# Third seven-product block and a fourth paired body in the projection stage of a hybrid decoder layer

## Chip, cores and metric

The kernel runs on one core of one Trainium2 chip. The metric is device time in microseconds of one execution. Engines are called PE (TensorE), DVE (VectorE), ACT (ScalarE), POOL (GpSimd) and SP (SyncE, which here only issues DMAs).

## What is computed

One layer of a decoder trunk on 256 tokens of width 2048, in float32. Shortened:

```python
h = _rmsnorm(x, norm_g[l])
qa, ka, va, za, qb, kb, vb, zb, fb, qm, zm, gl = _split_cols(h @ w_in[l], IN_WIDTHS)
oa = _dilated_mixture(qa, ka, va, rel_bias)           # 12 heads of 128, q and k normed
ob = _forgetting_attention(qb, kb, vb, log_f)         # 8 heads of 128, q and k normed
om = _memory_attention(qm, km, vm)                    # 4 heads of 256, k and v from mem
ua = (oa * silu(za)) @ w_proj_a;  ub = (ob * silu(zb)) @ w_proj_b;  um = (om * silu(zm)) @ w_proj_m
g = sigmoid(gl.reshape(B, S, 3, D_MODEL) + b_gate)
x = x + (g[:, :, 0] * ua + g[:, :, 1] * ub + g[:, :, 2] * um) @ w_out
```

## The kernel before

Nearly all the work is matrix products of the 256 tokens (two token halves of 128) with weights that stream from DRAM in loads of 1 MB: four k tiles of 128 rows by 512 columns. A weight is used in two parts: ACT copies it to a high part (`w_hi`, lines 752 and 996), DVE subtracts that from the weight for a low part (`w_lo`, lines 1177 and 1569), and PE makes three passes, tokens high by weight high, tokens high by weight low, tokens low by weight high. A *unit* is two k tiles of one 512-column chunk: 2 k tiles, 2 token halves, 3 passes, 12 matmuls of 512 columns (here a *chunk unit*). Raw weights lie in a ring of four loads; the parts lie in rings of four units, so ACT may start the high part of unit s only when PE has finished unit s-4 (`unit_used`), and SP may issue load i only when DVE has finished with load i-4 (`lo_done`).

A *body* g makes one head group: eight units each of q, k, v and z columns, 32 units. Bodies 0 to 6 are: 0 (dilated), 1 and 2 (memory), 3 and 4 (dilated), 5 and 6 (forgetting). In a body the attention of the group before is worked off beside the weight units, in fixed unit numbers that stand at the head of the file: scores at unit 1 on PE, softmax at 3 to 9, products with the values at 14 (17 for a memory group), output gating on DVE at 17 and 18 (20 and 21), its turn at 19 (22). Turning (transposing) takes a trip through DRAM: DVE transposes 32x32 blocks, SP writes four DMAs of 128 KB (`spread`, line 525), waits for them and reads 512 KB back (`gather`, line 529). The output's trip stands at loads 13 and 14 (`oz_turn`), the query's at 11 and 12, the key's after load 15.

Then follow the merge (gates and projections, four chunks of columns) and the output projection.

A *paired* body (4, 5 and 6, `FIRST_PAIRED = GROUPS - 3`) takes v and z columns together behind its 16 units of q and k: 2 k tiles by 2 token halves by 2 chunks are eight products, which a *block* makes with seven (a Strassen-like scheme, `block_unit` at line 2015). A block has four quarter units of 1, 2, 2 and 2 products, so 3, 6, 6 and 6 matmuls instead of 24. It needs sums of weights (`weight_sums`, line 1517: one DVE operation of 1024 elements, line 1541, a unit ahead of the block, and two of 512, lines 1549 and 1551, in its first unit) and sums of tokens (`sum_tokens`, line 1485), which are made once per half of the k tiles and split high and low. Half 0 serves blocks 0 and 1, half 1 serves blocks 2 and 3. The plan string `VALUES` gives the order behind unit 16: `0` and `1` are chunk units of v and z, `s` is a block. The products are folded together behind the last block (`values_copied` at 856, `values_folded` at 1571). The merge's plan `GATES` has four blocks in each pair, at "0s0s00s1s111".

In each engine's program the work of one unit is: weight sums, then the unit's own high or low part, then what stands beside it. PE takes units in order and waits for `hi_done` before a unit's first pass and `lo_done` before its second.

Of the kernel before, what the change touches and what calls it, by code (L numbers as in the profile page):

```python
# [68 lines left out]
LAST_M = M_GROUPS  # L69
# [31 lines left out]
U_TOKEN_SUMS = (7, 28)  # L101
U_Z_TAKE, U_Z_TANH, U_Z_GATE = (3, 4), (5, 6), (7, 8)
U_PRODUCTS, U_PAIRED_KSPLIT, U_PAIRED_BIAS = (34, 35), 33, 33
# [15 lines left out]
class Plan:  # L119
# [38 lines left out]
    def starts(self, s):  # L158
        first = {}
        for i, (kind, at, q, ld) in enumerate(self.units):  # L160
            for bank in (((2, 4), (3, 8))[at] if kind == "c" else ((1,), (2, 3), (5, 7), (4, 6))[q]):
# [10 lines left out]
VALUES = Plan("000000s11s1111", (("c", 0, 4), ("c", 0, 8), ("c", 0, 12), ("s", 0, 0), ("c", 1, 4), ("s", 0, 2), ("c", 1, 8),  # L172
                                 ("c", 1, 12)), 0, 7, ())
FIRST_OUT = NCH
FIRST_PAIRED = GROUPS - 3
# [36 lines left out]
def paired(g):  # L212

    return isinstance(g, int) and g >= FIRST_PAIRED

# [38 lines left out]
def hybrid_block(nc, x, mem, norm_g, mem_norm_g, w_in, b_forget, b_gate, rel_bias,  # L254
# [208 lines left out]
    with block as block:  # L463
# [3 lines left out]
        def _(sp):  # L467
# [87 lines left out]
            def oz_turn(a, i):  # L555

                if i == L_OZT:
                    sp.wait_ge(oz_turned, a + 1)
                    spread(turn_dram[2], oz_squares, oz_out)
                if i == L_OZT + 1:  # L560
                    sp.wait_ge(oz_out, 64 * a + 64)
                    gather(part(3 * 1024, 1024), turn_dram[2], oz_in)
# [169 lines left out]
        def _(act):  # L732
# [160 lines left out]
            def scale_q(kind, g):  # L893
# [8 lines left out]
                if fixed(g, LAST_M + 1):  # L902
                    act.wait_ge(ts_lo, 1)
# [35 lines left out]
            def split_late(g, s):  # L939
                if s == U_QSPLIT:  # L940
                    act.wait_ge(q_scaled, g + 1)
                    if not fixed(g, 0):
                        act.wait_ge(scores_done, 2 * g)
                    act.activation((first_q if fixed(g, 0) else late_q)[0], part(512, 512), ACT.Copy)\
                       .then_inc(mq_hi, 1)
                if s == (U_PAIRED_KSPLIT if paired(g) else U_KSPLIT):
                    act.wait_ge(kT_in, 16 * g + 16)
                    act.activation((first_k if fixed(g, 0) else late_k)[0], part(1024, 1024), ACT.Copy).then_inc(mk_hi, 1)
# [14 lines left out]
            def attention(kind, a, k0, s):  # L963
# [6 lines left out]
                later = 2 if kind == "m" else 0  # L970
                if s - later in U_SPLIT:
                    split_oz(k0, a, U_SPLIT.index(s - later))
# [25 lines left out]
            def token_sums_hi(i):  # L998

                act.wait_ge(token_sum, 6 * i + 6)  # L1000
                if i == 0:
                    act.wait_ge(unit_used, BODY_AT[LAST_M + 1])
# [6 lines left out]
            def body(kind, g, b, lc, attn):  # L1009

                u0 = BODY_AT[g]
                for s in range(PAIRED_U if paired(g) else BODY_U):
# [13 lines left out]
                    if fixed(g, LAST_M + 1) and s == U_TOKEN_SUMS[0] + 1:  # L1026
                        token_sums_hi(0)
# [11 lines left out]
                    if s == U_SCALE:  # L1039
                        scale_q(kind, g)  # L1040
# [48 lines left out]
            def merge_first(attn):  # L1089
                for s in range(MERGE_U):  # L1090
# [13 lines left out]
                    if s == U_TOKEN_SUMS[1] + 4:  # L1104
                        token_sums_hi(1)
# [60 lines left out]
        def _(dve):  # L1166
# [156 lines left out]
            def attention(kind, a, k0, s):  # L1323
# [15 lines left out]
                later = 2 if kind == "m" else 0  # L1339
                if s - later in U_SPLIT:  # L1340
                    split_oz(k0, a, U_SPLIT.index(s - later))
# [4 lines left out]
            def split_late(g, s):  # L1346
                if s == U_QSPLIT:
# [137 lines left out]
            def sum_tokens(i):  # L1485

                h = i % 2
                if i:
                    dve.wait_ge(scores_done, 2 * GROUPS)
                else:  # L1490
                    dve.wait_ge(mq_lo, LAST_M + 1)
# [25 lines left out]
            def weight_sums(n, s):  # L1517
# [3 lines left out]
                if s + 1 in plan.at:  # L1521
# [9 lines left out]
                    elif n == 1:  # L1531
                        dve.wait_ge(ts_lo, 2)
# [75 lines left out]
            def body(kind, g, attn, b=None):  # L1608
                u0 = BODY_AT[g]
                for s in range(PAIRED_U if paired(g) else BODY_U):  # L1610
# [21 lines left out]
                    if fixed(g, LAST_M + 1):  # L1632
                        if s == U_TOKEN_SUMS[0]:
                            sum_tokens(0)
                        if s == U_TOKEN_SUMS[0] + 2:
                            token_sums_lo(0)
                    if fixed(g, 1):
                        beside_second(s)
                    for w in range(2):
# [5 lines left out]
                        if s == U_TURN[w]:  # L1645
# [73 lines left out]
            def merge_first(attn):  # L1719
                u0, c = m0, c0  # L1720
                for s in range(MERGE_U):
# [10 lines left out]
                    if s == U_TOKEN_SUMS[1]:  # L1732
                        sum_tokens(1)
                    if s == U_TOKEN_SUMS[1] + 5:
                        token_sums_lo(1)
# [102 lines left out]
        def _(pe):  # L1838
# [227 lines left out]
            def values_pair(g, s):  # L2066
# [5 lines left out]
                if s == VALUES.at[0]:  # L2072
                    pe.wait_ge(ts_lo, 1)
# [131 lines left out]
```

## Time and profile before

| | |
|---|---|
| median of 3 runs | 1154.65 us (1154.52 to 1155.37) |
| profiled execution, device time | 1155.13 us |
| its span, first to last instruction | 1153.3 us |
| PE busy | 1146.0 us, 5235 matmuls |
| PE weight loads busy | 953.2 us |
| DVE busy | 875.6 us |
| ACT busy | 594.0 us |
| DMA | 276.12 MB, mean 239 GB/s |

Rows below come from this one profiled execution. Times in them are microseconds from the start of the span; "L1569" is a line of the kernel. A matmul's recorded length is longer than its distance to the next, since matmuls are pipelined: the distance between starts is what one costs.

### The profile page before, as it was taken

The numbers are of one execution on the slowest core, as the hardware profiler recorded it, in microseconds if no ns is written. First come the engines' busy times: TensorE is split into PE (matmuls) and PEld (weight loads), VectorE is DVE, ScalarE is ACT, GpSimd is POOL, SyncE is SP. The second block draws the span as 40 slices with busy tenths as digits, with TensorE's granted clock in tenths as the row PEclk, the third lists the DMA queues.
The fourth block names the chain that finished last, engine by engine and source line by source line (L and its number), as shares of the span: only waits on it lengthen the run. The fifth ranks groups of instructions, "written<-read, shape, count | busy, mean of one in ns | idle before, by whom it ended". The sixth has DMA issues, their size and how long they took to land.

```text
span 1153.3 us, 13866 instructions
## 1 busy us (share of the span) xinstructions
PE 1146.0 (99%) x5235; PEld 953.2 (83%) x5235; DVE 875.6 (76%) x1112; ACT 594.0 (51%) x736; POOL 44.3 (4%) x37
## 2 busy tenths in 40 slices
PE   8999999999999999999999999999999999999998
PEld 7788888888888888888888888888888888888887
DVE  6776587577667569778877865789769858988997
ACT  6565445445545536645645553545535545554643
POOL 1110000000010000000000000000000000000000
PEclk9999999999999999999999999999999999999999
DMA  9998789658576687777778886754865775485872
GB/s 335 312 284 307 253 268 334 210 194 292 175 263 229 236 261 234 244 256 221 263 245 264 265 252 212 228 170 161 292 208 183 248 254 175 158 287 183 274 245 101
DMA packets 148049, 276.12 MB, mean 239 GB/s; under 512 B 9805, under 2 KB 33029, under 8 KB 147984
## 3 DMA queue, kind: packets, MB, share of 16 engines
q1 hardware_dynamic: 135904, 258.31, 67.1%
q10 hardware_dynamic: 11600, 16.87, 5.0%
q8 instruction: 41, 0.67, 0.2%
q14 instruction: 24, 0.20, 0.0%
q0 software_dynamic: 480, 0.07, 0.0%
HBM read 251.34 MB, written 26.24 MB: 241 GB/s over the span
## 4 chain that ended last, share of the span: by engine, by line
PE 99%; DMA 0%; DVE 0%; issue 0%
PE acc L1865 22%; PE acc L1869 22%; PE acc L1873 22%; PE acc L2060 5%; PE acc L2056 5%; PE acc L2062 5%; PE side L2031 2%; PE side L2028 2%; PE side L2033 2%; PE acc L2031 1%; PE acc L2028 1%; PE acc L2033 1%; PE side L2060 1%; PE side L2062 1%; PE side L2056 1%; PE side L1907 1%
## 5 line engine op out<-in xcount | busy, mean ns | idle before, releaser
L1177 DVE TENSOR_TENSOR w_lo<-w_raw,w_hi 128x1024 fp32r<-128x1024 f32 x213 | 258.9, 1220 | 149.0 <-ACT w_hi L752 148.4
L752 ACT ACTIVATE w_hi<-w_raw 128x1024 fp32r<-128x1024 f32 x213 | 224.9, 1059 | 237.7 <-PE acc L1873 210.6
L1569 DVE TENSOR_TENSOR w_lo<-w_raw,w_hi 128x1024 fp32r<-128x1024 f32 x170 | 206.5, 1219 | 60.5 <-ACT w_hi L996 60.1
L996 ACT ACTIVATE w_hi<-w_raw 128x1024 fp32r<-128x1024 f32 x170 | 178.8, 1057 | 136.2 <-PE acc L1873 101.6
L1865 PE MATMUL acc<-w_hi,hT_hi 128*128 128x512 f32 x764 | 205.7, 391 | 0.0
L1869 PE MATMUL acc<-w_lo,hT_hi 128*128 128x512 f32 x764 | 204.3, 389 | 0.0
L1873 PE MATMUL acc<-w_hi,hT_lo 128*128 128x512 f32 x764 | 204.2, 389 | 0.0
L1869 PEld LDWEIGHTS acc<-w_lo,hT_hi 128*128 128x128 f32 x764 | 143.4, 188 | 30.0
L1873 PEld LDWEIGHTS acc<-w_hi,hT_lo 128*128 128x128 f32 x764 | 143.4, 188 | 29.9
L1865 PEld LDWEIGHTS acc<-w_hi,hT_hi 128*128 128x128 f32 x764 | 142.1, 188 | 29.4 <-issue 0.9
L996 ACT ACTIVATE w_hi<-group 128x1024 fp32r<-128x1024 f32 x48 | 51.0, 1062 | 70.2 <-PE acc L2062 58.3
L1569 DVE TENSOR_TENSOR w_lo<-group,w_hi 128x1024 fp32r<-128x1024 f32 x48 | 58.0, 1220 | 11.2 <-ACT w_hi L996 11.2
L2060 PE MATMUL acc<-w_lo,hT_hi 128*128 128x512 f32 x216 | 60.7, 389 | 0.0
L2056 PE MATMUL acc<-w_hi,hT_hi 128*128 128x512 f32 x216 | 60.7, 389 | 0.0
L2062 PE MATMUL acc<-w_hi,hT_lo 128*128 128x512 f32 x216 | 60.7, 389 | 0.0
L1865 PE MATMUL acc<-w_hi,ozT_hi 128*128 128x512 f32 x224 | 59.9, 389 | 0.0
L1869 PE MATMUL acc<-w_lo,ozT_hi 128*128 128x512 f32 x224 | 59.9, 389 | 0.0
L1873 PE MATMUL acc<-w_hi,ozT_lo 128*128 128x512 f32 x224 | 59.9, 389 | 0.0
L1873 PEld LDWEIGHTS acc<-w_hi,ozT_lo 128*128 128x128 f32 x224 | 42.0, 188 | 8.7
L1865 PEld LDWEIGHTS acc<-w_hi,ozT_hi 128*128 128x128 f32 x224 | 42.0, 188 | 8.7
L1869 PEld LDWEIGHTS acc<-w_lo,ozT_hi 128*128 128x128 f32 x224 | 42.1, 188 | 8.7
L2062 PEld LDWEIGHTS acc<-w_hi,hT_lo 128*128 128x128 f32 x216 | 40.5, 188 | 8.4
(286 smaller groups left out, 1485.7 us busy)
## 6 DMA issues: line engine op xcount, KB each, us to landing
w_raw<-in_w_in_dram SPq DMA_DIRECT2D x124, 1024.0 KB, 6.0
w_raw<-in_w_in_dram SPq DMA_DIRECT2D x39, 512.0 KB, 4.9
w_raw<-in_w_mem_kv_dram SPq DMA_DIRECT2D x16, 1024.0 KB, 5.7
w_raw<-in_w_proj_a_dram SPq DMA_DIRECT2D x12, 1024.0 KB, 7.5
w_raw<-in_w_proj_m_dram SPq DMA_DIRECT2D x8, 1024.0 KB, 8.2
w_raw<-in_w_proj_b_dram SPq DMA_DIRECT2D x8, 1024.0 KB, 5.0
w_raw<-in_w_out_dram SPq DMA_DIRECT2D x16, 512.0 KB, 5.0
w_raw<-in_w_out_dram SPq DMA_DIRECT2D x8, 1024.0 KB, 6.5
```

Source lines behind the costliest of these rows:

```text
L752: act.activation(whi[:, ring(u0, s)], raw[:, slot, UK * (s % 2):UK * (s % 2) + UK], ACT.Copy)\
L996: act.activation(whi[:, at], source, ACT.Copy).then_inc(hi_done, 1)
L1177: dve.tensor_tensor(wlo[:, ring(u0, s)], raw[:, (l0 + s // 2) % RING, UK * (s % 2):UK * (s % 2) + UK], whi[:, ring(u0, s)].bitcast(F32), A ...
L1569: dve.tensor_tensor(wlo[:, at], source, whi[:, at].bitcast(F32), ALU.subtract).then_inc(lo_done, 1)
L1865: pe.matmul(banks[t][:], x_pair[0][:, k + j, toks[t]], whi[:, at, j], start=first and j == 0, stop=False)
L1869: pe.matmul(banks[t][:], x_pair[0][:, k + j, toks[t]], wlo[:, at, j], start=False, stop=False)
L1873: o = pe.matmul(banks[t][:], x_pair[1][:, k + j, toks[t]], whi[:, at, j], start=False, stop=last and j == UK - 1)
L2028: pe.matmul(bank[:], a[0], whi[:, slot, i], start=names[i] in plan.starts(s), stop=False)
L2031: pe.matmul(bank[:], a[0], wlo[:, slot, i], start=False, stop=False)
L2056: pe.matmul(banks[t][:], x_pair[0][:, k + j, toks[t]], whi[:, slot, j], start=j == 0 and names[t] in plan.starts(s), stop=False)
L2060: pe.matmul(banks[t][:], x_pair[0][:, k + j, toks[t]], wlo[:, slot, j], start=False, stop=False)
L2062: o = pe.matmul(banks[t][:], x_pair[1][:, k + j, toks[t]], whi[:, slot, j], start=False, stop=j == UK - 1 and last)
```

## The change

It makes body 3 a paired body too, gives each paired body three blocks instead of two (the string goes from "000000s11s1111" to "0000s10s1s111", the first block from unit 22 to unit 20, a paired body from 36 to 38 units, of which ten instead of twelve behind unit 16 are chunk units), and with this orders the loads anew. Since the third block uses token sums of half 1, both halves are now made in body 3, at units 4 and 10, instead of at unit 7 of body 3 and unit 28 of the merge. In paired bodies query scaling moves from unit 22 to 24, the query's split from 24 to 27, the key's turn from 23 to 25, the output's splits from 26 and 27 to 30 and 33, the key's split from 33 to 35, folding from 34 and 35 to 36 and 37, the bias request from 33 to 37. The output's trip through DRAM stands wholly at load 12.

```diff
-U_TOKEN_SUMS = (7, 28)
+U_TOKEN_SUMS = (4, 10)
-U_PRODUCTS, U_PAIRED_KSPLIT, U_PAIRED_BIAS = (34, 35), 33, 33
+U_PRODUCTS, U_PAIRED_KSPLIT, U_PAIRED_BIAS = (36, 37), 35, 37
+U_PAIRED_SCALE, U_PAIRED_QSPLIT, U_PAIRED_TURN, U_PAIRED_SPLIT = 24, 27, (15, 25), (30, 33)
+L_PAIRED_OZT = (12, 12)
...
-VALUES = Plan("000000s11s1111", (("c", 0, 4), ("c", 0, 8), ("c", 0, 12), ("s", 0, 0), ("c", 1, 4), ("s", 0, 2), ("c", 1, 8),
-                                 ("c", 1, 12)), 0, 7, ())
+VALUES = Plan("0000s10s1s111", (("c", 0, 8), ("b", 0, 6), ("s", 0, 0), ("c", 0, 12), ("s", 0, 2), ("c", 1, 8), ("s", 0, 4),
+                                ("c", 1, 12)), 0, 5, ())
-FIRST_PAIRED = GROUPS - 3
+FIRST_PAIRED = LAST_M + 1
...
+def oz_split_at(kind, a):
+
+    later = 2 if kind == "m" else 0
+    return U_PAIRED_SPLIT if FIRST_PAIRED <= a + 1 < GROUPS else tuple(s + later for s in U_SPLIT)
...
             def oz_turn(a, i):
 
-                if i == L_OZT:
+                write, read = L_PAIRED_OZT if FIRST_PAIRED <= a + 1 < GROUPS else (L_OZT, L_OZT + 1)
+                if i == write:
                     sp.wait_ge(oz_turned, a + 1)
                     spread(turn_dram[2], oz_squares, oz_out)
-                if i == L_OZT + 1:
+                if i == read:
                     sp.wait_ge(oz_out, 64 * a + 64)
                     gather(part(3 * 1024, 1024), turn_dram[2], oz_in)
...
                 if fixed(g, LAST_M + 1):
-                    act.wait_ge(ts_lo, 1)
+                    act.wait_ge(ts_lo, 2)
...
             def split_late(g, s):
-                if s == U_QSPLIT:
+                if s == (U_PAIRED_QSPLIT if paired(g) else U_QSPLIT):
...
-                    if s == U_SCALE:
+                    if s == (U_PAIRED_SCALE if paired(g) else U_SCALE):
                         scale_q(kind, g)
...
-                if i:
-                    dve.wait_ge(scores_done, 2 * GROUPS)
-                else:
-                    dve.wait_ge(mq_lo, LAST_M + 1)
+                dve.wait_ge(mq_lo, LAST_M + 1)
...
-                        if s == U_TURN[w]:
+                        if s == (U_PAIRED_TURN if paired(g) else U_TURN)[w]:
                             turn(g, 2 * g + w, w)
...
                 if s == VALUES.at[0]:
-                    pe.wait_ge(ts_lo, 1)
+                    pe.wait_ge(ts_lo, 2)
                     pe.wait_ge(oz_done, 2 * g)
```

## Rows read from the trace of the kernel before

**Rows 1.** The page: busy time by engine, clock by slice, chain that ended last.
```profile
PE 1146.0 (99%) x5235; PEld 953.2 (83%) x5235; DVE 875.6 (76%) x1112; ACT 594.0 (51%) x736; POOL 44.3 (4%) x37
...
PEclk9999999999999999999999999999999999999999
...
PE 99%; DMA 0%; DVE 0%; issue 0%
```

**Rows 2.** Timeline, PE, body 6: start, length, line, operation, count.
```profile
624.50 1.07 PE L2056 MATMUL acc<-w_hi,hT_hi 128*128 128x512 f32 x4
...
629.94 0.39 PE L2028 MATMUL side<-w_hi,hT_hi 128*128 128x512 f32 x1
...
634.70 1.07 PE L2056 MATMUL acc<-w_hi,hT_hi 128*128 128x512 f32 x4
```

**Rows 3.** Timeline, DVE, body 5, end of the second block.
```profile
545.68 0.68 DVE L1321 TENSOR_TENSOR ozT_lo<-group,ozT_hi 128x512 fp32r<-128x512 f32 x1
546.28 0.68 DVE L1549 TENSOR_TENSOR group<-w_raw,group 128x512 f32<-128x512 f32 x1
...
547.61 0.68 DVE L1563 TENSOR_TENSOR w_lo<-w_raw,w_hi 128x512 fp32r<-128x512 f32 x1
548.21 1.22 DVE L1569 TENSOR_TENSOR w_lo<-w_raw,w_hi 128x1024 fp32r<-128x1024 f32 x1
549.35 1.22 DVE L1569 TENSOR_TENSOR w_lo<-group,w_hi 128x1024 fp32r<-128x1024 f32 x1
```

**Rows 4.** Timeline, DVE, body 6: key turn, last quarter of the first block.
```profile
626.98 1.24 DVE L1230 STREAM_TRANSPOSE group<-group 128x1024 f32<-128x1024 f32 x1
...
631.28 1.23 DVE L1569 TENSOR_TENSOR w_lo<-group,w_hi 128x1024 fp32r<-128x1024 f32 x1 [0.89 <-ACT w_hi L996]
```

**Rows 5.** Timeline, PE, output projection, where PE waited once.
```profile
1111.23 0.39 PE L2056 MATMUL acc<-w_hi,mT_hi 128*128 128x512 f32 x1
1111.64 0.50 PE L2060 MATMUL side<-w_lo,mT_hi 128*128 128x512 f32 x1
1111.98 0.39 PE L2060 MATMUL acc<-w_lo,mT_hi 128*128 128x512 f32 x1
```

**Rows 6.** Timeline, DVE, the same place.
```profile
1110.37 1.22 DVE L1569 TENSOR_TENSOR w_lo<-w_raw,w_hi 128x1024 fp32r<-128x1024 f32 x1
```

**Rows 7.** Timeline, DVE, body 3, low half of unit 23.
```profile
352.46 1.22 DVE L1177 TENSOR_TENSOR w_lo<-w_raw,w_hi 128x1024 fp32r<-128x1024 f32 x1
```

**Rows 8.** Timeline, PE, body 3, start of unit 20.
```profile
350.90 1.07 PE L1865 MATMUL acc<-w_hi,hT_hi 128*128 128x512 f32 x4
```

**Rows 9.** Timeline, SP's DMA queue, body 3.
```profile
355.95 0.34 SPq L529 DMA_DIRECT2D group<-turned_oz  x1
356.34 0.44 SPq L472 DMA_DIRECT2D w_raw<-in_w_in_dram  x1
356.82 3.22 SPq L525 DMA_DIRECT2D turned_k<-group  x4
365.94 0.34 SPq L529 DMA_DIRECT2D group<-turned_k  x1
```

**Rows 10.** DMA issues, KB, median landing; in flight at 796.1, 796.5, 353.6, 356.3.
```profile
w_raw<-in_w_in_dram SPq DMA_DIRECT2D x1, 1024.0 KB, 5.1
...
w_raw<-in_w_in_dram SPq DMA_DIRECT2D x2, 1024.0 KB, 6.2
...
w_raw<-in_w_in_dram SPq DMA_DIRECT2D x1, 1024.0 KB, 6.9
...
w_raw<-in_w_in_dram SPq DMA_DIRECT2D x1, 1024.0 KB, 8.2
```

**Rows 11.** Timeline, ACT, body 3, the key's split.
```profile
371.42 1.06 ACT L948 ACTIVATE mT_hi<-group 128x1024 fp32r<-128x1024 f32 x1 [2.36 <-DMA group<-turned_k]
```

**Rows 12.** Groups by line and shape, DVE: the token sums.
```profile
L1501 DVE TENSOR_TENSOR group<-hT_hi,hT_lo 128x512 f32<-128x512 f32 x4 | 2.6, 683 | 0.0
```

**Rows 13.** Windows, body 3, units 4 to 15: us, busy PE, PEld, DVE, ACT, POOL.
```profile
304.50:337.10 32.60, 32.60 (x145) 27.02 (x144) 25.30 (x31) 15.78 (x16) 2.54 (x1) 1.00 0.75 242
```

More of the change, by code:

```diff
@@ L969, in attention @@
                     act.activation(split_p[0], part(5120, 1024), ACT.Copy).then_inc(mp_hi, 1)
-                later = 2 if kind == "m" else 0
-                if s - later in U_SPLIT:
-                    split_oz(k0, a, U_SPLIT.index(s - later))
+                if s in oz_split_at(kind, a):
+                    split_oz(k0, a, oz_split_at(kind, a).index(s))
             def hi_pair(n, s):
@@ L1000, in token_sums_hi @@
                 act.wait_ge(token_sum, 6 * i + 6)
-                if i == 0:
+                if i < 2:
                     act.wait_ge(unit_used, BODY_AT[LAST_M + 1])
@@ L1025, in body @@
                         attention(*attn, s)
-                    if fixed(g, LAST_M + 1) and s == U_TOKEN_SUMS[0] + 1:
-                        token_sums_hi(0)
+                    if fixed(g, LAST_M + 1) and s - 1 in U_TOKEN_SUMS:
+                        token_sums_hi(U_TOKEN_SUMS.index(s - 1))
                     if fixed(g, 2) and s == 0:
@@ L1103, in merge_first @@
                         gate_bias(1, slice(CW, 2 * CW))
-                    if s == U_TOKEN_SUMS[1] + 4:
-                        token_sums_hi(1)
             def copy_first_product(n):
@@ L1338, in attention @@
                     turn_oz(a)
-                later = 2 if kind == "m" else 0
-                if s - later in U_SPLIT:
-                    split_oz(k0, a, U_SPLIT.index(s - later))
+                if s in oz_split_at(kind, a):
+                    split_oz(k0, a, oz_split_at(kind, a).index(s))
             def low(pair, src):
@@ L1346, in split_late @@
             def split_late(g, s):
-                if s == U_QSPLIT:
+                if s == (U_PAIRED_QSPLIT if paired(g) else U_QSPLIT):
                     dve.wait_ge(mq_hi, g + 1)
@@ L1531, in weight_sums @@
                     elif n == 1:
-                        dve.wait_ge(ts_lo, 2)
+                        dve.wait_ge(scores_done, 2 * GROUPS)
                     elif n < FIRST_OUT:
@@ L1632, in body @@
                     if fixed(g, LAST_M + 1):
[L1633 to L1636, printed above, removed]
+                        if s in U_TOKEN_SUMS:
+                            sum_tokens(U_TOKEN_SUMS.index(s))
+                        if s - 2 in U_TOKEN_SUMS:
+                            token_sums_lo(U_TOKEN_SUMS.index(s - 2))
                     if fixed(g, 1):
@@ L1731, in merge_first @@
                                 gate_in(0, i, t, acc[i % 2][t])
[L1732 to L1735, printed above, removed]
                     if s in (30, 31):
```

## The prediction

> **What bounds the kernel now.** I read the page first: PE is busy for 99% of the span, the clock row shows full speed in every slice, and the chain that ended last is PE for 99% of its length [rows 1]. Busy time alone doesn't say that PE works at its pace, so I went to PE's timeline in body 6. Two chunk units, 24 matmuls, start at 624.50 and end where the block begins at 629.94: 5.44 us, 0.2267 us a matmul. The block, 21 matmuls, takes 4.76 us: 0.2267 again [rows 2]. There is no gap to win; only fewer matmuls, or a gap that appears, can move the time. So the question has two parts: how many matmuls go, and whether VectorE (DVE), which must make the low half of each weight unit before PE's second pass, keeps up. In body 5 DVE's rows stand one behind the other with no idle time at the end of the second block [rows 3].
>
> **Matmuls removed.** A chunk unit is 12 matmuls; a block is 3+6+6+6 = 21 and takes the place of two chunk units, 24. The old plan has 12 chunk units and 2 blocks, 186; the new one has 10 and 3, 183. Bodies 4, 5 and 6 lose 3 each. Body 3 goes from 192 in its second half to 183 and loses 9. Together 18, times 0.2267: **4.08 us** less [rows 2]. Loads are 16 a body before and after, 1 MB each.
>
> **What DVE has to do for it.** Prices, start to start where DVE is never idle [rows 3]: 1.14 for a 128x1024 operation (548.21 to 549.35), 0.60 for one of 512 (545.68 to 546.28), 1.33 for the two dependent weight sums (546.28 to 547.61). A key turn costs about the same as a 1024 operation, 1.16 (it lasts 1.24 against 1.23 [rows 4]). Each block therefore costs DVE 1.14+1.33+0.60+3x1.14 = 6.49 while PE needs 4.76 for it; a chunk unit costs 1.14 against PE's 2.72. The missing 1.73 a block has to come out of DVE's lead. That lead is set anew in every block, since the high half of a unit can only start when PE has left the unit four before: in body 6 the low half of the block's last quarter starts at 631.28, after a wait, 1.34 after PE's start of the block at 629.94 [rows 2, 4].
>
> Take PE's start of the new first block (unit 20) as zero. DVE starts the last quarter at 1.34 and, by the order of the new code, then has up to the low half of unit 34: ten more 1024 operations before it (low halves of 24, 25, 27, 28, 29, 30, 32, 33 and weight sums ahead of units 26 and 31), with the first one eleven, 12.5; five of 512 (26, 31, the query split at 27, the output splits at 30 and 33), 3.0; two pairs of sums, 2.65; the key turn at 25, 1.16; and 1.22 until the last one ends. That is 20.5, so it ends at 21.9. PE wants it for its second pass on unit 34 after 21+24+21+12+17 = 95 matmuls, 21.5. DVE is **0.36 us late**. Counted the same way for unit 32 it is 0.20 late, but those waits are not additional: DVE's end at unit 34 decides. Before, the second block lay behind two chunk units and nothing followed it closely.
>
> What a wait costs over its lateness is seen near the end of the kernel, where PE did wait once for DVE: the low half ended at 1111.59 [rows 6], the matmul due at 1111.46 is on record at 1111.64 and the next one comes 0.34 later instead of 0.23 [rows 5]. So 0.05 to react and 0.11 for a weight load that nothing hides, and I take 0.18 in all. A body of kind 4, 5 or 6 loses 0.36+0.18 = **0.55 us**, three of them 1.65. Behind unit 34 the same sum for the key split and the two folding steps ends just short of PE's needs, so I add nothing.
>
> **Body 3** has more in the same place. Its memory attention is taken out two or three units later, and DVE turns its output at unit 22, between the low halves of the block. In the trace the low half of unit 23 begins at 352.46, 1.56 after PE's unit 20 at 350.90 [rows 7, 8]. That is 0.22 more: 0.58 late, 0.75 with the wait's own cost. Then the queue of SyncE. In the new order the output's round trip stands at load 12, ahead of load 13: its writes are issued and its read follows at 355.95 [rows 9], 5.05 on my clock, and the loads 13, 14 (in two halves) and 15 go out behind it, at 5.4 to 6.8. Load 14 carries the third block, and DVE wants it after seven operations of 1024, the turn, two of 512 and one pair of sums, at 1.56+11.6 = 13.2. A single 1 MB load landed in 5.1; issued 0.4 behind another it took about 7.3 (6.2 is the mean of the two) [rows 10], so 2.7 for each MB that queues. Bound from below: as the pair, both in 0.4+7.3 = 7.7 after the first issue, at 5.4+7.7 = 13.1, nothing late. Bound from above: in this very place two such loads behind the same read took 6.9 and 8.2 [rows 10]; with 8.2 for load 13 and 2.9 more for load 14 it lands at 16.5, 3.3 late. The read in front is 0.5 MB in small rows, so I take a value near the middle, 1.5. Body 3 loses 0.75+1.5 = **2.25 us** (0.75 to 4.1).
>
> [...]
>
> **Moved at no cost.** The second token sum goes from the merge to body 3: six operations, each at most 0.68 [rows 12], and a split of 1.22 [rows 3], 5.3 at the most. DVE is idle for 7.3 of the 32.6 us of units 4 to 15 there [rows 13], which covers it; in the merge its going frees only DVE, which PE didn't wait for. Both token-sum waits of PE at unit 20 are met eight units earlier. PE's waits for the key's chunk move to units 21 and 24, while DVE takes that chunk at 21 and 22, three units ahead of PE. Scaling and query split move on ScalarE, which has idle time in each unit. The bias request goes to the last unit; its consumer, unit 3 of the next body, is three chunk units (8.2 us) behind it at the least, and a late bias would first use up DVE's lead there. In bodies 4 to 6 the output's round trip sits between loads 12 and 13 and ends before load 13 is due. The key's write and read queue behind load 15, as before; in body 3 of the trace they took from 356.82 to beyond 371 and ScalarE stood 2.36 us for them [rows 9, 11]. Unit 35 is where that now ends, and there is about 2 us of slack for it.
>
> **Sum.** -4.08 + 1.65 + 2.25 = -0.2 on the profiled execution's 1155.13, which is 0.5 over the median of 1154.65. On the median's scale: **1154.5**.
>
> **Rivals.** (a) DVE never gets late: small errors of 0.02 a step in a chain of 20 would be enough, and the merge's pairs already run four blocks each with PE at 99%. Then the whole saving stands, 1154.65-4.08 = 1150.6. Against it: those pairs have nothing but weight work between the blocks, here five other operations. Chance 0.12. (b) Only body 3's load is on time: losses 2.4, 1153.0; this is inside the forecast. (c) Slower: the key's round trip. If it lands more than 2 us later than I reckon, ScalarE, which needs it at unit 35 ahead of the high half of unit 36, stops in all four bodies; with body 3's 2.36 as the idle time [rows 11] less half of it in slack, 1 to 1.2 each on top of my sum, 1154.5+4 = 1158.5. For it: three loads go out within 2.5 us just ahead of it. Against: the split stands two units later than before. 0.14. (d) The plan does not cut what it says, and the matmul count stays at 5235: 1154.7 or above; 0.02.
>
> **Chances.** My forecast with its bounds (losses between 2.4 and 6.5, so 1153.0 to 1157.0) has 0.72; (a) 0.12, (c) 0.14, (d) 0.02. The range reaches to 1151.3 and 1157.0, for a stall smaller than reckoned is the commoner miss. A measurement of this kernel can tell about 0.2%, 2.3 us: faster means under 1152.3. (a) and a part of the forecast's low end give 0.23, slower 0.14, same 0.63.
>
> **What would show it.** The page must count 18 matmuls fewer, 5217. PE's second pass at units 32 to 34 of bodies 4 to 6 should wait about half a microsecond on DVE's low half, and DVE should have no idle time from unit 23 to there. In body 3 the weight sum ahead of unit 31 should wait for its load, 1 to 2 us. If PE shows no gap at these places, my chain of DVE prices is wrong and (a) holds; gaps at unit 36 with ScalarE waiting for the turned key mean (c).

## The result and the profile after

| | before | after |
|---|---|---|
| median of 21 runs each, us | 1154.88 | 1157.20 |
| lowest to highest, us | 1154.27 to 1157.03 | 1156.15 to 1159.09 |
| ratio after / before | | 1.0020 (95% interval 1.0014 to 1.0026) |
| profiled execution: span, own time, us | 1153.3, 1155.13 | 1155.5, 1157.44 |

The change costs 2.3 us. The forecast was 1154.5 us, with a range up to 1157.0; the median of 1157.20 lies 0.2 above that range. The page of the kernel after has these lines in answer to [rows 1] (busy us, share of the span, instructions; granted clock in 40 slices; the chain that ended last):

```profile
PE 1146.0 (99%) x5217; PEld 948.6 (82%) x5217; DVE 901.8 (78%) x1148; ACT 604.7 (52%) x751; POOL 42.5 (4%) x37
...
PEclk9999999999999999999999999999999999999999
...
PE 93%; DVE 5%; DMA 1%; issue 0%; SPq 0%; ACT 0%; DVEq 0%; ACTq 0%
```

The 18 matmuls are gone, the clock stands at full speed as before, and still PE is busy for the same 1146.0 us. A matmul is recorded for 0.39 us where one starts every 0.23, so a start that is up to 0.16 late leaves no gap in the busy time, and the matmuls that waited are on record with 0.49 or 0.50 (rows below). The chain of waits tells more here: it was PE for 99% and is now PE for 93%, with VectorE (DVE) in 5% of it and transfers in 1%.

To find where the time went I took the start of every body on PE's timeline. The starts of bodies 3, 4 and 5 before (start us, length, line, operation):

```profile
290.69 0.39 PE L1865 MATMUL acc<-w_hi,hT_hi 128*128 128x512 f32 x1
...
383.54 0.39 PE L1865 MATMUL acc<-w_hi,hT_hi 128*128 128x512 f32 x1
...
474.28 0.39 PE L1865 MATMUL acc<-w_hi,hT_hi 128*128 128x512 f32 x1
```

And after, the same view:

```profile
291.07 0.39 PE L1863 MATMUL acc<-w_hi,hT_hi 128*128 128x512 f32 x1
...
385.57 0.39 PE L1863 MATMUL acc<-w_hi,hT_hi 128*128 128x512 f32 x1
...
476.37 0.39 PE L1863 MATMUL acc<-w_hi,hT_hi 128*128 128x512 f32 x1
```

Body 3 took 92.85 us and takes 94.50. It has 9 matmuls less, 9 x 0.2267 = 2.04, so it loses 1.65 + 2.04 = **3.69 us**. Body 4 went from 90.74 to 90.80 with 3 matmuls less (0.68) and loses **0.73** (the unrounded starts give 0.73, these 0.74). The same subtraction gives 0.77 and 0.73 for bodies 5 and 6, nothing for bodies 0 to 2, and -0.13 from there to the end. The start of the execution adds 0.38, which differs from one execution to the next (below). Together 3.69 + 2.23 - 0.13 + 0.38 = 6.2, against the 4.08 saved: +2.1, the difference of the two spans within 0.1. Below, "loss" always means this: a body's length, less its length before, plus the matmuls it saves.

**Bodies 4 to 6.** PE's timeline of body 4: the start of unit 20, and the third block (units 31 to 34), with the weight load (PEld) of its last low half:

```profile
445.04 0.39 PE L2026 MATMUL side<-w_hi,hT_hi 128*128 128x512 f32 x1
...
462.71 0.39 PE L2026 MATMUL side<-w_hi,hT_hi 128*128 128x512 f32 x1
463.15 0.49 PE L2029 MATMUL side<-w_lo,hT_hi 128*128 128x512 f32 x1
463.49 0.39 PE L2031 MATMUL side<-w_hi,hT_lo 128*128 128x512 f32 x1
...
463.95 0.40 PE L2026 MATMUL acc<-w_hi,mT_hi 128*128 128x512 f32 x1
464.29 0.50 PE L2029 MATMUL acc<-w_lo,hT_hi 128*128 128x512 f32 x1
464.63 0.40 PE L2029 MATMUL acc<-w_lo,mT_hi 128*128 128x512 f32 x1
...
467.16 0.19 PEld L2029 LDWEIGHTS acc<-w_lo,hT_hi 128*128 128x128 f32 x1 [0.24 <-DVE w_lo L1571]
467.18 0.48 PE L2029 MATMUL acc<-w_lo,hT_hi 128*128 128x512 f32 x1
467.50 0.39 PE L2029 MATMUL side<-w_lo,mT_hi 128*128 128x512 f32 x1
```

And DVE there, in its own timeline:

```profile
446.38 1.23 DVE L1571 TENSOR_TENSOR w_lo<-group,w_hi 128x1024 fp32r<-128x1024 f32 x1 [0.83 <-ACT w_hi L1004]
447.52 1.22 DVE L1571 TENSOR_TENSOR w_lo<-w_raw,w_hi 128x1024 fp32r<-128x1024 f32 x1
...
455.72 2.35 DVE L1571 TENSOR_TENSOR w_lo<-group,w_hi 128x1024 fp32r<-128x1024 f32 x2
458.20 1.23 DVE L1543 TENSOR_TENSOR group<-w_raw 128x1024 f32<-128x1024 f32 x1
...
460.48 0.69 DVE L1327 TENSOR_TENSOR ozT_lo<-group,ozT_hi 128x512 fp32r<-128x512 f32 x1
...
465.28 0.68 DVE L1327 TENSOR_TENSOR ozT_lo<-group,ozT_hi 128x512 fp32r<-128x512 f32 x1
465.88 1.22 DVE L1571 TENSOR_TENSOR w_lo<-group,w_hi 128x1024 fp32r<-128x1024 f32 x1
```

DVE waits for another engine once, before the last quarter of the first block at 446.38, and then for none up to unit 34 and past it. PE's steps where a low half (w_lo) is wanted are 0.44 and 0.34 (unit 31), then 0.34 and 0.34 (unit 32), then 0.32 (unit 34), in place of 0.23. So far this is the mechanism that the prediction describes.

Its sum can be checked on these rows. From PE's start of unit 20 at 445.04 to the last quarter's low half at 446.38 it is 1.34, as reckoned. The low half of unit 34 ends at 465.88+1.22 = 467.10, 20.7 after 446.38 where 20.5 had been reckoned. So it ends 22.06 behind the start of unit 20, and PE wanted it at 21.54 (95 matmuls): it is 0.52 to 0.53 late, not 0.36. The missing 0.2 is one term. The weight sum at 458.20 stands right behind the low half of unit 29, and the code makes it wait for the end of that one (`lo_done`): it starts 0.13 after the end (455.72+2.35 = 458.07), where an operation that waits for nothing starts 0.09 before the recorded end of the last one (446.38 to 447.52, recorded as 1.23). It was priced at 1.14 and costs 1.35.

**Body 3.** Here it is something else. DVE's timeline of body 3 after:

```profile
343.39 1.23 DVE L1543 TENSOR_TENSOR group<-w_raw 128x1024 f32<-128x1024 f32 x1 [6.04 <-PE side L1921]
...
350.84 0.88 DVE L1312 SCALAR_TENSOR_TENSOR group<-side,rden,group 128x256 f32<-128x256 f32 x2
...
353.41 1.25 DVE L1321 STREAM_TRANSPOSE group<-group 128x1024 f32<-128x1024 f32 x1
...
355.20 1.22 DVE L1571 TENSOR_TENSOR w_lo<-group,w_hi 128x1024 fp32r<-128x1024 f32 x1
...
367.41 1.23 DVE L1543 TENSOR_TENSOR group<-w_raw 128x1024 f32<-128x1024 f32 x1 [0.51 <-DMA w_raw<-in_w_in_dram]
```

Line 1543 is the first weight sum of the block. It is issued at unit 19, one unit ahead of the block, and it writes into the part of the group's memory that holds the values. So it waits for the products of probabilities and values, `pv_done`. In a group of kind "ab" they stand at unit 14. In a memory group, and body 3 handles one, `M_LATER` puts them at unit 17. DVE stands still for 6.04 us, and the low half of unit 19, the statistics, both output gates and the output's turn queue behind the waiting instruction. Before, body 3 had no block and so no weight sum: DVE made the low half, the statistics and the first gate from 338.99 to 343.46 with no idle time between them, and turned the output at 350.67. Now it turns it at 353.41. PE's side of it:

```profile
351.82 0.47 PE L2026 MATMUL side<-w_hi,hT_hi 128*128 128x512 f32 x1 [0.38 <-issue]
...
355.55 0.39 PE L2026 MATMUL side<-w_hi,mT_hi 128*128 128x512 f32 x1
356.48 0.50 PE L2029 MATMUL acc<-w_lo,hT_hi 128*128 128x512 f32 x1 [0.55 <-DVE w_lo L1571]
...
369.83 0.50 PE L2058 MATMUL acc<-w_lo,hT_hi 128*128 128x512 f32 x1 [0.54 <-DVE w_lo L1571]
```

PE begins unit 20 about half a microsecond late, since it waits there for the gated output (the second gate ends at 350.84+0.88 = 351.72), and is then stopped at unit 23 (355.55 to 356.48), in the second block, at unit 30 (0.54 of idle time at 369.83) and in the third block. SyncE's queue moves with it: the turned output is written at 354.69 and read at 358.28, where it was 351.94 and 355.95 before.

```profile
354.69 1.77 SPq L533 DMA_DIRECT2D turned_oz<-group  x4
358.28 0.34 SPq L537 DMA_DIRECT2D group<-turned_oz  x1
358.66 0.43 SPq L480 DMA_DIRECT2D w_raw<-in_w_in_dram  x1
359.14 0.51 SPq L606 DMA_DIRECT2D w_raw<-in_w_in_dram  x1
```

The 3.69 us can be added up in the same way as for body 4. The low half of unit 34 ends 24.50 behind PE's start of unit 20, 2.43 later than in body 4: 2.05 of it since the low half of unit 23 comes 3.39 behind unit 20 and not 1.34, and 0.38 for the load. With the 0.54 by which PE starts unit 20 late and the 0.73 of the other bodies it makes 3.70.

### The profile page after: what moved, and what is told of

It is laid out like the page before. It is cut to its first block, busy times and chain, and to the rows that moved or that the text cites. A ratio compares the mean times of both kernels' runs of the same rounds, so it can differ in the third digit from the quotient of the medians.

```text
span 1155.5 us, 13931 instructions
## 1 busy us (share of the span) xinstructions
PE 1146.0 (99%) x5217; PEld 948.6 (82%) x5217; DVE 901.8 (78%) x1148; ACT 604.7 (52%) x751; POOL 42.5 (4%) x37
## 4 chain that ended last, share of the span: by engine, by line
PE 93%; DVE 5%; DMA 1%; issue 0%; SPq 0%; ACT 0%; DVEq 0%; ACTq 0%
PE acc L1863 21%; PE acc L1867 21%; PE acc L1871 21%; PE acc L2054 5%; PE acc L2058 5%; PE acc L2060 5%; DVE w_lo L1571 2%; PE side L2029 2%; PE side L2031 2%; PE side L2026 2%; PE acc L2029 1%; PE acc L2031 1%; PE acc L2026 1%; PE side L2058 1%; PE side L2060 1%; PE side L2054 1%
## 5 line engine op out<-in xcount | busy, mean ns | idle before, releaser
L1183 DVE TENSOR_TENSOR w_lo<-w_raw,w_hi 128x1024 fp32r<-128x1024 f32 x197 | 238.8, 1220 | 121.8 <-ACT w_hi L761 121.5
L761 ACT ACTIVATE w_hi<-w_raw 128x1024 fp32r<-128x1024 f32 x197 | 207.3, 1058 | 204.7 <-PE acc L1871 195.0
L1571 DVE TENSOR_TENSOR w_lo<-w_raw,w_hi 128x1024 fp32r<-128x1024 f32 x180 | 218.9, 1220 | 59.2 <-ACT w_hi L1004 59.0
L1004 ACT ACTIVATE w_hi<-w_raw 128x1024 fp32r<-128x1024 f32 x180 | 189.3, 1057 | 143.9 <-PE acc L1871 107.8
L1863 PE MATMUL acc<-w_hi,hT_hi 128*128 128x512 f32 x700 | 188.6, 391 | 0.0
L1867 PE MATMUL acc<-w_lo,hT_hi 128*128 128x512 f32 x700 | 187.2, 389 | 0.0
L1871 PE MATMUL acc<-w_hi,hT_lo 128*128 128x512 f32 x700 | 187.1, 389 | 0.0
L1867 PEld LDWEIGHTS acc<-w_lo,hT_hi 128*128 128x128 f32 x700 | 131.4, 188 | 27.5
L1871 PEld LDWEIGHTS acc<-w_hi,hT_lo 128*128 128x128 f32 x700 | 131.4, 188 | 27.4
L1863 PEld LDWEIGHTS acc<-w_hi,hT_hi 128*128 128x128 f32 x700 | 130.1, 188 | 27.0 <-issue 0.9
L1004 ACT ACTIVATE w_hi<-group 128x1024 fp32r<-128x1024 f32 x60 | 63.7, 1062 | 82.2 <-PE acc L2060 65.0
L1571 DVE TENSOR_TENSOR w_lo<-group,w_hi 128x1024 fp32r<-128x1024 f32 x60 | 72.3, 1220 | 10.0 <-ACT w_hi L1004 10.0
L2058 PE MATMUL acc<-w_lo,hT_hi 128*128 128x512 f32 x232 | 65.1, 390 | 0.5 <-DVE w_lo L1571 0.5
L2054 PE MATMUL acc<-w_hi,hT_hi 128*128 128x512 f32 x232 | 65.0, 389 | 0.0
L2060 PE MATMUL acc<-w_hi,hT_lo 128*128 128x512 f32 x232 | 64.9, 389 | 0.0
L2058 PEld LDWEIGHTS acc<-w_lo,hT_hi 128*128 128x128 f32 x232 | 43.5, 188 | 10.0 <-DVE w_lo L1571 1.0
L2060 PEld LDWEIGHTS acc<-w_hi,hT_lo 128*128 128x128 f32 x232 | 43.5, 188 | 9.1
L2054 PEld LDWEIGHTS acc<-w_hi,hT_hi 128*128 128x128 f32 x232 | 43.5, 188 | 9.1
```

Source lines behind the costliest of these rows:

```text
L761: act.activation(whi[:, ring(u0, s)], raw[:, slot, UK * (s % 2):UK * (s % 2) + UK], ACT.Copy)\
L1004: act.activation(whi[:, at], source, ACT.Copy).then_inc(hi_done, 1)
L1183: dve.tensor_tensor(wlo[:, ring(u0, s)], raw[:, (l0 + s // 2) % RING, UK * (s % 2):UK * (s % 2) + UK], whi[:, ring(u0, s)].bitcast(F32), A ...
L1571: dve.tensor_tensor(wlo[:, at], source, whi[:, at].bitcast(F32), ALU.subtract).then_inc(lo_done, 1)
L1863: pe.matmul(banks[t][:], x_pair[0][:, k + j, toks[t]], whi[:, at, j], start=first and j == 0, stop=False)
L1867: pe.matmul(banks[t][:], x_pair[0][:, k + j, toks[t]], wlo[:, at, j], start=False, stop=False)
```

## The experiments

Every kernel below is the kernel after with the edit that stands with it, or with that of an earlier experiment beside it where the text says so. All medians are us. They come from 6 to 33 runs each and differ by tenths between sessions, so small differences are read from the losses of the bodies. "Before" is the kernel before on the same chip in the same session.

| | median | before | ratio, 95% interval | loss in body 3 | in bodies 4, 5, 6 |
|---|---|---|---|---|---|
| after | 1157.20 | 1154.88 | 1.0014 to 1.0026 | 3.69 | 0.73, 0.77, 0.73 |
| e1 body 3 as before | 1155.19 | 1155.27 | 0.9989 to 1.0007 | 0.00 | 0.73, 0.72, 0.73 |
| e2 key turn at 22 | 1156.80 | 1155.27 | 1.0004 to 1.0022 | 3.91 | 0.50, 0.50, 0.47 |
| e3 products at 15 | 1154.25 | 1155.27 | 0.9980 to 0.9998 | 0.73 | 0.73, 0.73, 0.75 |
| e4 both | 1153.66 | 1155.27 | 0.9976 to 0.9994 | 0.46 | 0.46, 0.46, 0.47 |
| e5 all moved | 1151.30 | 1154.98 | 0.9956 to 0.9980 | 0.25 | 0, 0, 0 |
| e6 splits only | 1153.27 | 1154.98 | 0.9975 to 0.9993 | 0.55 | 0.59, 0.57, 0.61 |
| e7 one more operation | 1156.98 | 1154.98 | 1.0007 to 1.0025 | 1.49 | 1.46, 1.45, 1.45 |
| e8 one load earlier | 1156.96 | 1154.98 | 1.0008 to 1.0026 | 3.35 | 0.73, 0.73, 0.73 |
| e9 query split back | 1151.80 | 1155.13 | 0.9957 to 0.9981 | 0.24 | 0, 0, 0 |
| e10 products late again | 1154.74 | 1155.13 | 0.9987 to 1.0005 | 3.29 | 0, 0, 0 |

**Is body 3 one loss and bodies 4 to 6 another?** The first experiment gives body 3 its old plan back.

```diff
-FIRST_PAIRED = LAST_M + 1
+FIRST_PAIRED = GROUPS - 3
```

> Body 3 is an ordinary body again; bodies 4 to 6 keep three blocks. 9 matmuls fewer than before instead of 18, so -2.04 us. If the loss in body 3 (3.7 us in the changed kernel's trace between its unit 16 and its end) comes from its own new wait, it goes wholly, and bodies 4 to 6 keep their 0.75 each: -2.04 + 2.25 = +0.2 us against the kernel before, about 1155.1. If what body 3 lost is merely handed on (loads or DVE's lead carried into body 4), bodies 4 to 6 would change as well and the total would lie away from that.

Measured: 1155.19 us, no loss in body 3 and the other three unchanged. The three bodies cancel their own saving: 3 x 0.68 = 2.04 against 3 x 0.73 = 2.2. The whole slowdown of the kernel after is body 3.

**Does DVE's wait for the products make body 3's loss?** The products with values of a memory group go from unit 17 to 15. The same number also moves what follows them on DVE: the output gates from units 20 and 21 to 18 and 19, the output's turn from 22 to 20.

```diff
-M_LATER = 3
+M_LATER = 1
```

> M_LATER 1 instead of 3: PE makes the memory attention's products with the values at unit 15 instead of 17 (in bodies 2 and 3), DVE gates at 18 and 19 and turns the output at 20. Theory wait: DVE's 6.0 us of idle time ahead of the first weight sum of body 3 falls to 2 to 3 us, the first losses of body 3 (units 20 and 23, 1.4 us) go, the output's trip is early enough for loads 13 to 15 and the load waits at units 30 and 31 go as well; body 3 then loses what bodies 4 to 6 lose, 0.75, instead of 3.7: about -2.9 us, 1154.3. Theory queue alone (the output's trip at load 12 holds load 14 back): only the 0.5 us that DVE waited for the load comes back, 1156.7.

Measured: 1154.25 us. Body 3 loses 0.73, what the others lose, and the wait before the weight sum is gone. DVE's timeline of this kernel has only a wait for ScalarE left there, ahead of the low half:

```profile
342.08 1.22 DVE L1571 TENSOR_TENSOR w_lo<-w_raw,w_hi 128x1024 fp32r<-128x1024 f32 x1 [2.99 <-ACT w_hi L1004]
343.22 0.87 DVE L1312 SCALAR_TENSOR_TENSOR group<-side,rden,group 128x256 f32<-128x256 f32 x2
```

The late place of products, gates and turn is worth 3.69 - 0.73 = 2.96 us, the load of the third block included. The wait is the larger part of it, by the rows: against the time at which PE was due at unit 20, the low half of unit 19 (344.53 in the kernel after) comes 2.26 us later than in e3, and one output gate more, 0.68, lies between it and the low half of unit 23; e3 has 0.37 of idle time there. No run has the wait without the late gates, so this parting is worked out and not shown.

**How much of body 3 is the queue of loads?** Load 14 is asked for before the queue waits for the turned output.

```diff
-L_PAIRED_OZT = (12, 12)
+L_PAIRED_OZT = (12, 13)
```

> The kernel after with the order of SyncE's queue changed in one place: the read of the turned output stands behind load 13 and not behind load 12 of the block, so that load 14, the third block's last but one, is asked for before the queue waits for the turned output's writes to land. Theory (body 3 lost its lead to VectorE's wait of 6.04 us for the products with values, and the queue's order only adds the 0.51 us that VectorE waits for the third block's load): body 3 loses 3.2 to 3.7 us, bodies 4 to 6 0.73 us each as before, the time within 0.5 us of the kernel after. Rival (the loads behind the output's trip set the end of body 3): body 3 loses 1.5 to 2 us less, 1155.3 us.

Measured: 1156.96 us, body 3 loses 3.35. DVE no longer waits for a load in the third block, the 6.04 us at unit 19 are still there, and 3.69 - 3.35 = 0.34 us is all that the load had added to it. The rival's 1155.3 falls.

**Does the key's turn make the chain late?** The scaling goes back to unit 22, and the turn goes there too, one unit ahead of its place before (23).

```diff
-U_PAIRED_SCALE, U_PAIRED_QSPLIT, U_PAIRED_TURN, U_PAIRED_SPLIT = 24, 27, (15, 25), (30, 33)
+U_PAIRED_SCALE, U_PAIRED_QSPLIT, U_PAIRED_TURN, U_PAIRED_SPLIT = 22, 27, (15, 22), (30, 33)
```

> Key turn on DVE at unit 22 instead of 25, query scaling at unit 22 instead of 24, all else as in the changed kernel. Theory DVE chain: DVE stands idle 0.9 us ahead of the low half of unit 23 and is never idle from there to unit 34; the turn (1.16 us) moved ahead of that idle time shortens the chain by about 0.9 us, and the 0.7 to 0.75 us lost in each of bodies 4, 5 and 6 goes (-2.2 us), with up to 0.9 us less in body 3: about 1154.2. Theory loads or ScalarE: the waits at units 31 to 34 stay, about 1157.2.

Measured: 1156.80 us. In bodies 4 to 6 only 0.23 to 0.27 us of the loss went, not all of it, and body 3, for which up to 0.9 less was expected, lost 3.91 in place of 3.69. Behind its wait there is no idle time for the turn to fill: the turn pushes the low half of unit 23, and PE's step there is 2.20 us where it was 0.93. With the edit of e3 beside it:

> Both edits together. If the two causes are independent, DVE's chain and body 3's wait, nearly all losses go and the whole saving of 18 matmuls stands: 1154.9 - 4.1 = 1150.8, with up to 0.5 us left over. If they share one cause, the sum is less than e2 and e3 together.

Measured: 1153.66 us, 0.46 us left in each of the four bodies. My expectations for e2 and e4 had been too good by about the same amount, 2.6 and 2.9 us, and DVE's timeline of e4 shows why:

```profile
452.61 1.23 DVE L1571 TENSOR_TENSOR w_lo<-group,w_hi 128x1024 fp32r<-128x1024 f32 x1 [0.44 <-ACT w_hi L1004]
453.97 1.23 DVE L1543 TENSOR_TENSOR group<-w_raw 128x1024 f32<-128x1024 f32 x1
455.11 1.22 DVE L1571 TENSOR_TENSOR w_lo<-w_raw,w_hi 128x1024 fp32r<-128x1024 f32 x1
456.24 0.69 DVE L1327 TENSOR_TENSOR ozT_lo<-group,ozT_hi 128x512 fp32r<-128x512 f32 x1
...
461.05 0.69 DVE L1327 TENSOR_TENSOR ozT_lo<-group,ozT_hi 128x512 fp32r<-128x512 f32 x1
461.65 1.22 DVE L1571 TENSOR_TENSOR w_lo<-group,w_hi 128x1024 fp32r<-128x1024 f32 x1
```

The last quarter of the second block, unit 29, cannot start before ScalarE's high half, and that waits for PE. Once DVE comes there early it stands for 0.44 us: what is taken out ahead of unit 29 beyond that point buys nothing. Behind unit 29, two splits of the turned output, 0.60 us each, stand in the way of the third block. The low half of unit 34 ends at 461.65+1.22 = 462.87, 21.81 behind PE's start of unit 20 (441.06): 0.27 late.

**Is it DVE's operations and not something beside them?** A dose of the suspected cause: one more DVE operation behind unit 33, on top of e3.

```diff
+                if t and FIRST_PAIRED <= a + 1 < GROUPS:
+                    dve.tensor_tensor(lo, oz_landed[:, t], hi.bitcast(F32), ALU.subtract).then_inc(twice, 1)
+                    dve.wait_ge(twice, a + 2 - FIRST_PAIRED)
                 dve.tensor_tensor(lo, oz_landed[:, t], hi.bitcast(F32), ALU.subtract).then_inc(oz_lo, 1)
```

> The kernel after with M_LATER 1 and the subtraction of the second output split, which stands between units 33 and 34, made twice on VectorE in each of the four paired bodies (the second writes the same values and waits for the first: 0.60 us and the restart). Nothing else is touched. Theory (VectorE's chain sets unit 34): 0.60 to 0.75 us more in each body, 2.4 to 3.0 us in all, 1156.7 to 1157.3 us, against 1154.25 us with M_LATER 1 alone. Rival (weight loads or ScalarE set it, VectorE only waits beside them): no change, 1154.3 us.

Measured: 1156.98 us, that is 2.7 more than e3 (1154.25, of another session; their ratios to before, 1.0016 and 0.9989, are 0.0027 apart, 3.1 us). Each body loses 0.70 to 0.76 more. The copy takes 0.71 on DVE's timeline (462.50 to 463.21), and PE stops for it in unit 34 (DVE's rows, then PE's):

```profile
462.50 0.69 DVE L1329 TENSOR_TENSOR ozT_lo<-group,ozT_hi 128x512 fp32r<-128x512 f32 x1
463.21 0.69 DVE L1331 TENSOR_TENSOR ozT_lo<-group,ozT_hi 128x512 fp32r<-128x512 f32 x1
463.82 1.22 DVE L1575 TENSOR_TENSOR w_lo<-group,w_hi 128x1024 fp32r<-128x1024 f32 x1
```

```profile
464.13 0.39 PE L2030 MATMUL side<-w_hi,mT_hi 128*128 128x512 f32 x1
465.10 0.50 PE L2033 MATMUL acc<-w_lo,hT_hi 128*128 128x512 f32 x1 [0.58 <-DVE w_lo L1575]
```

An added DVE operation goes one for one into the time. There is no slack left in this stretch, and DVE sets it. It also shows which of the waits counts. The low half of unit 34 is 0.27 late in e4, 0.53 in the kernel after and 1.26 here (465.04, unit 20 at 442.24), and the bodies lose 0.46, 0.73 and 1.46: each time the lateness at unit 34 and 0.2 more. The waits at units 31 and 32 are inside that and not on top of it.

**Taking the splits out of it.** On top of e3, the two output splits go to units 27 and 35, turn and scaling stay:

```diff
-M_LATER = 3
+M_LATER = 1
+U_PAIRED_SCALE, U_PAIRED_QSPLIT, U_PAIRED_TURN, U_PAIRED_SPLIT = 24, 27, (15, 25), (27, 35)
```

> The kernel after with M_LATER 1 and only the two splits of the turned output moved, from units 30 and 33 to 27 and 35; turn, scaling and query split stay at 25, 24 and 27. Work ahead of unit 29 is as much as before, plus one split of 0.60 us that now stands ahead of it. Theory (the lateness is built after unit 29, the work ahead is partly absorbed since VectorE's lead is set anew there): the loss of each body falls from 0.73 to 0.2 us or less, 1152 us. Rival (the whole stretch from unit 23 on is one chain without slack, so that an operation moved from behind unit 29 to ahead of it changes nothing): only the second split counts, 0.73 less 0.60 is 0.13 at unit 34, but 0.5 stays at units 31 and 32, 1153.5 us.

Measured: 1153.27 us, 0.55 to 0.61 left: a miss for the theory and close to the rival's 1153.5. But the rival too had the place wrong: the wait has moved forward in the body, to the low half of unit 30, behind unit 29. PE's timeline of e6:

```profile
456.41 1.07 PE L2054 MATMUL acc<-w_hi,hT_hi 128*128 128x512 f32 x4
457.61 1.21 PE L2058 MATMUL acc<-w_lo,hT_hi 128*128 128x512 f32 x4
```

The step is 1.20 where four matmuls take 0.91. With the turn still at 25, DVE has no idle time between unit 23 and unit 29 that the split could fill, so it pushes what follows.

**Both kinds of move together.** The query's split goes to unit 24 as well.

```diff
+M_LATER = 1
+U_PAIRED_SCALE, U_PAIRED_QSPLIT, U_PAIRED_TURN, U_PAIRED_SPLIT = 22, 24, (15, 22), (27, 35)
```

> The kernel after with M_LATER 1 and the turn and scaling at unit 22 as before, and beside them the query's split at unit 24 in place of 27 and the two splits of the turned output at units 27 and 35 in place of 30 and 33. VectorE then has nothing of 0.60 us but one subtraction between the second block's last quarter and the third block's end, where it had two. Theory (the remaining 0.46 to 0.47 us of each body is VectorE's chain from unit 29 on, in which the two output splits stand at 0.60 us each, 1.20 us against a remaining lateness of about 0.3 us): no wait of TensorE above 0.1 us is left in units 20 to 34, the profile loses nothing in the four bodies, and the time is the kernel before less the whole 4.08 us of matmuls, 1150.8 to 1151.5 us. Rival (the weight loads or ScalarE's share of the third block, which the splits do not touch, set the end): 0.46 us stays in each body, 1153.7 us. Second rival (the key's round trip, whose issue does not move, is late for unit 36): a new wait of 0.3 to 1 us at unit 35 or 36 in each body, 1153 to 1155 us.

Measured: 1151.30 us, ratio 0.9968 (0.9956 to 0.9980), nothing lost in bodies 4 to 6 and 0.25 in body 3. The page of e5:

```profile
PE 1142.5 (99%) x5217; PEld 950.1 (83%) x5217; DVE 902.1 (78%) x1148; ACT 604.9 (53%) x751; POOL 41.0 (4%) x37
...
PE 99%; DMA 0%; DVE 0%; issue 0%
```

DVE does the same 1148 operations as in the kernel after and is as busy as there, in another order. The chain of waits is PE for 99% again, which alone would not prove much: e4's page has the same 99% with 1.85 us still lost. PE is not stopped for the key either, so the second rival in that expectation falls. The 0.25 in body 3, where none was expected, begins at unit 30, where PE's weight load waits 0.25 us for the low half. This version is faster than both kernels, by 0.3% against the kernel before. Is the query's split part of that?

```diff
+M_LATER = 1
+U_PAIRED_SCALE, U_PAIRED_QSPLIT, U_PAIRED_TURN, U_PAIRED_SPLIT = 22, 27, (15, 22), (27, 35)
```

> The kernel with all moved (M_LATER 1, turn and scaling at unit 22, query split at 24, output splits at 27 and 35), with the query's split alone put back to unit 27. Theory (VectorE has about 0.3 us of slack less by this 0.60 us operation when the first output split is at the same unit, and both stand ahead of the second block's last quarter at unit 29): a small loss of 0.1 to 0.4 us returns in each body, 1151.7 to 1152.9 us. Rival (the lead is set anew at unit 29 by ScalarE, so that nothing ahead of it counts): no loss, 1151.3 us.

Measured: 1151.80 us. By the median alone the theory's 1151.7 to 1152.9 would stand, but the two medians lie within each other's spread (6 runs each), and the losses are those of e5, with the low half of unit 29 at the same time in bodies 4 to 6 (12.84 behind unit 20 in both). The rival holds: the query's split can stay at 27. The turn's move makes the room ahead of unit 29, and the output split fills it.

**The two causes apart, from the other side.** All moved as in e5, but the products with values at unit 17 again, and gates and turn with them; the diff is against e5:

```diff
-M_LATER = 1
+M_LATER = 3
```

> The kernel with all moved, with the products with values of a memory group put back to unit 17 (M_LATER 3, as in the kernel before and after). It parts the two losses: bodies 4 to 6 have no such wait, so they should lose nothing; body 3 should keep the loss of VectorE's wait for those products. Theory (two independent causes): body 3 loses about 3 us (3.69 less the 0.73 that the moves take away), 1154.3 us, bodies 4 to 6 0.0. Rival (body 3's loss comes from the order of the third block's work as well and goes with the moves): under 1 us in body 3, 1151.5 to 1152.3 us.

Measured: 1154.74 us, bodies 4 to 6 lose nothing, body 3 loses 3.29, and the wait of 6.0 us at unit 19 is back. The late products, gates and turn cost 3.29 - 0.25 = 3.04 here and 2.96 by e3: it does not depend on the order of the third block.

## Why the prediction was wrong, step by step

**Matmuls removed** was right: 5217 of them, and e9 shows the saving nearly whole, with body 3 at 91.05 us for 92.85 before (2.04 less 0.24). Its whole profile is 4.2 us shorter than that of before, at a start that took 0.3 us less.

**The DVE chain of bodies 4 to 6** was right in its mechanism and place, and too small in size. I had 0.55 us a body and three bodies lost 0.73, 0.77, 0.73: 2.23 for my 1.65. DVE waits for no other engine from unit 23 on, as foretold, and e7 shows that its chain sets the time. The mis-sized term is the 0.36 by which DVE was to be late: it measured 0.53, because the weight sum ahead of unit 31 waits for the low half in front of it and costs 1.35, not 1.14. The wait's own cost, 0.18, measured 0.2. That "DVE's end at unit 34 decides" held: PE's stretched steps in body 4 are 0.21, 0.11, 0.11, 0.11 and about 0.10 over the usual 0.23, but e4, the kernel after and e7 lose what the lateness at unit 34 says, and nothing more for the waits ahead of it.

**Body 3** is the step that failed. It starts from [rows 7, 8], where the low half of unit 23 begins 1.56 us behind PE's unit 20, and takes it that the new order keeps this lead. In the kernel after the two rows are 351.82 and 355.20, 3.38 us apart, and PE's unit 20 is itself half a microsecond late. What I left out is a wait that the change moves and does not name: the weight sum of the first block, now issued at unit 19, stands behind `pv_done`, and in a memory group the products come at unit 17. I had listed waits of PE, ScalarE and SyncE that the change moves, under **Moved at no cost**, but not this one of DVE, which is in no line of the diff: only the number 20 in the new plan moves it. Nor had I listed PE's own wait for both gates (`oz_done`) at unit 20, which stood at unit 22 in paired bodies and is met 0.54 late here. With the late gates and turn that go with it, and with the load that it makes late, the wait costs 3.0 us by e3 and by e10; both use the same edit.

**Load 14** of the same part was over-sized. I took 1.5 us (0 to 3.3). DVE waited 0.51 for it and e8 prices it at 0.34. Most of the difference is not the transfer. In the kernel after, the load is there 9.1 us after the read of the turned output was issued (358.28 to 367.41); I had taken 9.65, between bounds of 8.05 and 11.45. DVE itself came late to it. With my clock for DVE and the measured 9.1 the load would be about 1.0 late, an estimate; no run has the trip at the time that I reckoned with, and in e3 it is earlier, since the turn is at unit 20. The upper bound also rests on a misreading: of the two loads of 6.9 and 8.2 us in [rows 10], the first was in flight at 353.6, ahead of the read at 355.95 and not behind it [rows 9]. The Trainium skill ("DMA: Bandwidth & Descriptors", section "Anatomy of one DMA — SWDGE (gpsimd) path") fits 2.0 us plus bytes over 436 GB/s to one DMA, for DMAs issued from GpSimd. For these 2.5 MB, issued from SyncE and taken as one transfer, it would give 8.0 us, an estimate; the trace has 9.1, and 5.1 for 1 MB alone [rows 10] where the fit gives 4.4.

**The sum.** Foretold losses: 1.65 + 2.25 = 3.9. Measured: 2.23 + 3.69 = 5.9. Of the 2.0 between them, 0.6 is DVE's longer chain in bodies 4 to 6, and 1.4 is body 3: 3.0 for the unseen wait and what goes with it and 0.73 for the chain, in place of 0.75 and 1.5. By the losses the kernel should be 5.9 - 4.1 = 1.8 us slower. The medians say 2.3 with an interval of 1.6 to 3.0, so the rest is within the noise; in the profiled execution 0.38 of it is the start.

**The rivals.** (a), DVE never late, did not happen, but e5 and e9 come near its time, 1150.6, by order alone: 1151.30 and 1151.80. (b) had body 3's load on time; in e3 no load is waited for, and it takes 1154.25 and not 1153.0. (c), the key's round trip, came near the measured time for the wrong reason: half of its mark is there, for ScalarE waits for the turned key in bodies 4 and 5 too, but PE is not stopped behind it. PE's last stretched step in the blocks of these bodies is the one in unit 34, for DVE. ScalarE's row in body 4 of the kernel after:

```profile
466.29 1.06 ACT L957 ACTIVATE mT_hi<-group 128x1024 fp32r<-128x1024 f32 x1 [1.25 <-DMA group<-turned_k]
```

So ScalarE had the slack for it, as I had reckoned (about 2 us).

## What to carry to other kernels

When a block of work is moved to an earlier point, list every wait that its first instruction carries, also those that no line of the diff touches, and look up when each is met in every kind of group that the code serves; what is queued behind that instruction pays too. Where one engine runs without slack between two points at which it is made to wait, moving an operation ahead of the first point helps only as far as there is idle time to fill there: find the idle time, put the operation in it, and count operations between the points. In such a chain look for the operation that waits for the one just before it on the same engine, for it costs more than its kind: 1.35 in place of 1.14 us here. And where a chain makes another engine wait several times, it is the last lateness that sets the time.

## What the runs showed of the hardware

A matmul that waits for a low half is followed by a second stretched step. In the kernels above, the step behind such a wait in the paired bodies is mostly 0.33 to 0.34 us in place of 0.23 (463.15 to 463.49 and 464.29 to 464.63 in the kernel after, 465.10 to 465.44 in e7). So a wait costs about 0.11 us beyond the late start. It does so even where the data are there before the matmul is due: the low half of unit 34 ends at 467.10 and its matmul starts on time at 467.18, but the weight load ahead of it, due about 0.2 earlier, waits until 467.16, and the next step is 0.32. These steps do not add up over a block when the engine that is waited for goes on without idle time: it decides where the block ends.

The start of the execution, up to the second body, took from 0.4 us less to 0.8 us more than in the profile of before, among eleven profiles of kernels that are alike in that part. That is as large as one body's loss here. The length of body 1 agrees to 0.11 us in all of them, that of body 2 to 0.01. With differences this small the stage by stage subtraction resolves what one span can't.

On DVE an operation that waits for nothing starts 0.08 to 0.09 us before the recorded end of the one ahead (1.14 for 1.22 us, 0.60 for 0.69); one that waits for the result of the one ahead starts 0.03 after it in the pair of weight sums (461.08 to 461.80 in the kernel after) and 0.13 after it at 458.20.
